# Stage boundaries of an eight-core encoder layer: order of tasks, of loads and of ACT work

### What is the reference?

```python
x = x + 0.5 * swiglu_ffn(rms_norm(x, ffn1_norm), ffn1_w_in, ffn1_w_out)     # "first FFN"
h = rms_norm(x, mix_norm); proj = h @ w_in                                  # uv, q, k, v, gates
u, va = split(gelu(uv))
a_out = u * (W_s @ rms_norm(va) + b)            # gating, 128-token chunks, 8 groups
w = softmax(q1 k1 + bias) - lam * softmax(q2 k2 + bias);  b_out = rms_norm(w @ v)
x = x + (g_a * (a_out @ w_proj_a) + g_b * (b_out @ w_proj_b)) @ w_out
x = x + 0.5 * swiglu_ffn(rms_norm(x, ffn2_norm), ffn2_w_in, ffn2_w_out)     # "second FFN"
x = rms_norm(x, final_norm)
```

### What does the change do?

Four things are changed. (a) For tile 0 the gating chain reads its own copy of the tile's input (`hb0`), starts once two K/V blocks are under way, and goes ahead of Q; the other blocks fill in behind. (b) In the second sequence Q is recorded ahead of the last eighth of the K/V tasks. (c) `second_begin` requests x ahead of its weights, holds its first norm back by 14 clock units and is listed ahead of `post_tasks(11)`. (d) In the first FFN's prologue the scale of a block is recorded behind the square of the next block, and `small_math` is cut in three: vector preparation in unit 7, matmuls (four banks) and the DRAM round trip in unit 9, the rest in unit 14.

```diff
+        hb0 = Alloc(hb0_off)("hb0", BF16, [8, 512])      # over obn and boT
...
 def first_begin():
                 rings[0] = Ring(range(3), pieces, fill)
+                parts = []
+                na(0, parts)
                 for b in range(8):
-                    na(b)
+                    if b < 7:
+                        na(b + 1, parts)
+                    parts[b]()                # the scale, norm_a's second half
                     if b + 3 < 8:
                         nload(b + 3)
...
 def second_begin():
-                rings[0] = Ring(range(2), pieces, fill)
                 for b in range(3):
                     nload(b)
+                rings[0] = Ring(range(2), pieces, fill)
                 wout_load(0, 6)
                 wout_load(6, 5)
-                tasks = []
+                come = Task(0.0, lambda: None, [])
+                tasks = [come]
...
-                    ta = Task(0.0, do_na, [(norms[-1], 3.0)] + ([(loaded[-2], None)] if len(loaded) > 1 else []) if norms else [])
+                    ta = Task(0.0, do_na, [(come, 14.0)] + ([(norms[-1], 3.0)] if norms else [])
+                              + ([(loaded[-2], None)] if len(loaded) > 1 else []))
...
-                            if u == 8:
+                            if u == 7:
+                                small_rb()
+                            if u == 9:
+                                small_strips()
+                            if u == 14:
                                 small_math()
...
-            def pre_tasks(t):
+            def pre_tasks(t, uv_first=()):
...
-                        cell["h"] = hring.get(t)
+                        cell["h"] = hring.get(t) if t else 0
...
-                last = [(rel, 0)]
+                last = list(uv_first) or [(rel, 0)]
...
             banks[0] = all_banks
+            if not record:
+                A("sp", lambda e: e.dma_start(out=hb0.rearrange("p k t -> p (k t)"), in_=hTd.ap()[0]), reads=[("hTd", 0)],
+                  writes=["hb0"], dma_ch="hb0")
             kv = kv_tasks(0, 4)
-            qt, uv, end = pre_tasks(0)
-            n = len(kv) * 3 // 4
-            qt[0].deps.append((kv[n - 6], None))
-            run_tasks(kv[:n] + qt + uv + kv[n:], clock)
+            qt, uv, end = pre_tasks(0, [(kv[12], 0.0)])
+            qt[0].deps.append((end, 6.0))
+            run_tasks(kv[:18] + uv + qt + kv[18:], clock)
             attention(0, 4, [])
             kv = kv_tasks(4, 8)
             qt, uv, end = pre_tasks(4)
-            run_tasks(kv + qt, clock)
+            n = len(kv) * 7 // 8
+            qt[0].deps.append((kv[n - 6], None))
+            run_tasks(kv[:n] + qt + kv[n:], clock)
             attention(4, 8, uv)
-            run_tasks(post_tasks(11, [], []) + ([] if record else f2_begin()), clock)
+            run_tasks(([] if record else f2_begin()) + post_tasks(11, [], []), clock)
```

More of the change, by code:

```diff
@@ L431, in build_program @@
         wp = [tv("wp0", BF16, [4096])]
+        hb0_off = tv.off
         obn = tv("obn", BF16, [4, 512])
         boT = tv("boT", BF16, [4, 512])
+        assert tv.off == hb0_off + 8192
+        hb0 = Alloc(hb0_off)("hb0", BF16, [8, 512])
         AT = [tv("AT%d" % i, BF16, [4, 512]) for i in range(3)]
@@ L555, in rms_of, with norm_a @@
               reads=[key, "mhalf"], writes=[key])
-        def norm_a(src, src_res):
+        def norm_a(src, src_res, later=None):
             i = nblk[0]
@@ L564, in norm_a, with scale @@
             rms_of(src, src_res, D, 1.0 / 32.0, f_junk, "f_junk", ss, rs, key)
-            xn = f_xn[i % 2]
-            A("act", lambda e: e.mul(out=xn, in_=src, mul=rs), reads=[src_res, key], writes=["f_xn%d" % (i % 2)])
+            def scale():
+                xn = f_xn[i % 2]
+                A("act", lambda e: e.mul(out=xn, in_=src, mul=rs), reads=[src_res, key], writes=["f_xn%d" % (i % 2)])
+            if later is None:
+                scale()
+            else:
+                later.append(scale)
             return i
@@ L632, in nload, with na @@
                 loads[b] = x_load(src, b)
-            def na(b):
-                state[b] = norm_a(f_xb[loads[b]], "f_xb%d" % loads[b])
+            def na(b, later=None):
+                state[b] = norm_a(f_xb[loads[b]], "f_xb%d" % loads[b], later)
             def nb(b):
@@ L942, in get @@
                     if "h" not in cell:
-                        cell["h"] = hring.get(t)
+                        cell["h"] = hring.get(t) if t else 0
+                    if "q" not in cell:
                         cell["q"] = wring.get(Q_P)
-                    return (thT[cell["h"]], "thT%d" % cell["h"], wp[cell["q"]].rearrange("p (k c) -> p k c", k=8),
-                            "wp%d" % cell["q"])
+                    hT, hres = (thT[cell["h"]], "thT%d" % cell["h"]) if t else (hb0, "hb0")
+                    return hT, hres, wp[cell["q"]].rearrange("p (k c) -> p k c", k=8), "wp%d" % cell["q"]
                 tasks = []
@@ L965, in end @@
                     wring.release(cell["v"])
-                    hring.release(cell["h"])
+                    if t:
+                        hring.release(cell["h"])
                 end = Task(0.0, end, last)
                 tasks.append(end)
-                end.deps.extend((ch[4], 0) for ch in qk_done[-4:])
+                if not uv_first:
+                    end.deps.extend((ch[4], 0) for ch in qk_done[-4:])
                 return tasks[:nq], tasks[nq:], end
@@ L978, in mm @@
                 def mm(which, half):
-                    hT, hres = thT[cell["h"]], "thT%d" % cell["h"]
+                    hT, hres = (thT[cell["h"]], "thT%d" % cell["h"]) if t else (hb0, "hb0")
                     if j == 0:
@@ L1346, in small_loads, with small_rb @@
             load_gcol(2, "ffn2_norm")
-        def small_math():
+        def small_rb():
             for h in range(4):
@@ L1353, in small_math, with small_strips @@
                   reads=["s_rb", ("s_rbB", h)], writes=[("s_rbB", h)])
-                A("pe", lambda e, h=h: e.matmul(out=psbank(6 + (h % 2)), lhsT=s_rbB[0:32, h, :], rhs=s_oh[0:32, :],
+            A("dve", lambda e: e.tensor_copy(out=s_wb, in_=s_w), reads=["s_w"], writes=["s_wb"])
+        def small_strips():
+            for h in range(4):
+                A("pe", lambda e, h=h: e.matmul(out=psbank(4 + h), lhsT=s_rbB[0:32, h, :], rhs=s_oh[0:32, :],
                                                 start=True, stop=True),
-                  reads=[("s_rbB", h), "s_oh"], writes=[("ps", 6 + (h % 2))])
-                A("dve", lambda e, h=h: e.tensor_copy(out=s_g[:, h, :], in_=psbank(6 + (h % 2))),
-                  reads=[("ps", 6 + (h % 2))], writes=[("s_g", h)])
+                  reads=[("s_rbB", h), "s_oh"], writes=[("ps", 4 + h)])
+                A("dve", lambda e, h=h: e.tensor_copy(out=s_g[:, h, :], in_=psbank(4 + h)),
+                  reads=[("ps", 4 + h)], writes=[("s_g", h)])
             for h in range(4):
@@ L1365, in small_math @@
                   reads=[("gscr", h)], writes=[("s_T", h)], dma_ch=("gl", h))
+        def small_math():
             for res, t, f in ((("gq", 0), gq, 0.125), ("gbias", gbias, 0.5), ("gsgu", gsgu, 0.5),
@@ L1379, in small_math @@
             A("act", lambda e: e.activation(out=s_le, in_=s_ls, func=AF.Exp), reads=["s_ls"], writes=["s_le"])
-            A("dve", lambda e: e.tensor_copy(out=s_wb, in_=s_w), reads=["s_w"], writes=["s_wb"])
             for g in range(8):
```

### Where does the old version spend its time?

How to read it: one execution, slowest core, us unless ns; L and a number is a source line. 1 busy time by engine, 2 the same in 40 slices (tenths; PEclk the granted TensorE clock), 3 DMA queues, 4 the chain that set the end, 5 groups by cost and what they waited for, 6 DMA issues and landing times.

```text
span 5597.6 us, 91394 instructions; the slowest of 8 cores (5578.1 to 5597.6 us)
## 1 busy us (share of the span) xinstructions
PE 5276.1 (94%) x33523; PEld 2653.7 (47%) x34064; DVE 1883.6 (34%) x3290; ACT 2414.2 (43%) x2966; POOL 514.4 (9%) x864
## 2 busy tenths in 40 slices
PE   6999999999978999999999999999969999999999
PEld 2444444444435445445555555555534444444444
DVE  3222222222355444554343343442222222222222
ACT  2222322221247555377777777777733122121211
POOL 1110101100121000410010000000000000000000
PEclk9999999999989999999999999999989999999999
DMA  9773537652310333212212222222172232222222
GB/s 185 157 160 115 137 123 147 152 131 87 125 61 30 129 117 112 76 65 93 101 65 93 91 73 95 81 79 88 70 196 100 97 110 109 98 109 105 103 79 76
DMA packets 198998, 590.33 MB, mean 105 GB/s; under 512 B 45568, under 2 KB 99456, under 8 KB 167328
## 3 DMA queue, kind: packets, MB, share of 16 engines
q1 hardware_dynamic: 114528, 536.16, 27.2%
q0 software_dynamic: 84032, 48.27, 7.6%
HBM read 531.99 MB, written 125.83 MB: 118 GB/s over the span
## 4 chain that ended last, share of the span: by engine, by line
PE 88%; ACT 3%; issue 3%; DVE 3%; DMA 2%; POOL 1%; DVEq 0%; ACTq 0%; SPq 0%; POOLq 0%
PE ps L701 32%; PE ps L746 16%; PE ps L1217 10%; PE ps L789 7%; PE ps L1188 7%; PE ps L1076 6%; PE ps L1092 3%; PE ps L1117 3%; PE ps L1198 3%; ACT arena L1205 2%; PE ps L573 1%; DMA arena<-ffn_w_in 1%; PE ps L851 0%; DVE arena L1245 0%; DMA arena<-xin 0%
## 5 line engine op out<-in xcount | busy, mean ns | idle before, releaser
L701 PE MATMUL ps<-arena 128*128 128x512 bf16 x8262 | 1835.8, 380 | 26.2 <-DMA arena<-ffn_w_in 11.1
L1205 ACT ACTIVATE arena<-ps,arena 128x1024 bf16<-128x1024 f32 x1280 | 1367.6, 1117 | 436.2 <-PE ps L1188 232.7
L701 PEld LDWEIGHTS ps<-arena 128*128 128x128 bf16 x8448 | 825.3, 98 | 1000.2 <-issue 32.5
L746 PE MATMUL ps<-arena 128*128 128x512 bf16 x4140 | 909.2, 379 | 4.4
L706 DVE TENSOR_TENSOR arena<-ps,arena 128x512 bf16<-128x512 f32 x528 | 365.2, 692 | 1390.7 <-PE ps L701 1071.0
L1217 PE MATMUL ps<-arena 128*128 128x129 bf16 x10240 | 815.1, 222 | 10.5 <-DVE arena L1223 6.7
L704 ACT ACTIVATE arena<-ps 128x512 f32<-128x512 f32 x528 | 312.8, 594 | 1081.7 <-PE ps L701 1081.5
L1217 PEld LDWEIGHTS ps<-arena 128*128 128x128 bf16 x10240 | 612.3, 98 | 244.1 <-issue 229.0
L746 PEld LDWEIGHTS ps<-arena 128*128 128x128 bf16 x4224 | 411.8, 98 | 489.9
L550 ACT ACTIVATE arena<-arena 128x1024 bf16<-128x1024 f32 x192 | 202.7, 1056 | 972.5 <-DVE arena L549 953.2
L1188 PE MATMUL ps<-arena 64*128 64x512 bf16 x2560 | 505.2, 389 | 62.8 <-ACT arena L1205 52.2
(11 more groups left out here) (94 smaller groups left out, 3075.5 us busy)
## 6 DMA issues: line engine op xcount, KB each, us to landing
arena<-wscr SPq DMA_DIRECT2D x185, 1024.0 KB, 5.1
arena<-wscr SPq DMA_DIRECT2D x96, 768.0 KB, 4.6
arena<-xin SPq DMA_DIRECT2D x96, 512.0 KB, 7.5
arena<-x2d SPq DMA_DIRECT2D x96, 512.0 KB, 5.6
arena<-hTd SPq DMA_DIRECT2D x36, 1024.0 KB, 6.1
x1d<-arena SPq DMA_DIRECT2D x48, 512.0 KB, 2.6
arena<-x1d SPq DMA_DIRECT2D x48, 512.0 KB, 5.0
x2d<-arena SPq DMA_DIRECT2D x48, 512.0 KB, 2.8
```

The source lines that it names most:

```text
L701: A("pe", lambda e, k=k, w=w, col=col, bank=bank, c=c, t=t: e.matmul(out=psbank(bank), lhsT=w[:, k, col:col + 128], rhs=xnT[c % 2][:, k, t ...
L746: A("pe", lambda e, s=s, j=j, half=half, bank=bank: e.matmul(out=psbank(bank), lhsT=act_of(s)[:, j * 128:(j + 1) * 128], rhs=wout[:, s, ha ...
L1205: A("act", lambda e: e.activation(out=PT[slot], in_=PS[pi][:, :], func=AF.Exp, bias=bt[:, h:h + 1]), reads=[("ps", 2 * pi), ("ps", 2 * pi ...
```

### How long did it take before?

| | us |
|---|---|
| median of 3 (lowest, highest) | 5607.15 (5605.64, 6041.4) |
| profiled execution: its time; span of the slowest core | 5599.12; 5597.6 |
| PE busy in that span | 5276.1 (94%) |
| ACT, DVE, POOL busy | 2414.2, 1883.6, 514.4 |
| granted TensorE clock, mean of the slowest core | 0.981 |

### Did it help?

| | before | after |
|---|---|---|
| median of all 5, us | 5614.51 | 5564.62 |
| lowest, us | 5605.64 | 5554.76 |
| span of the slowest core, us | 5597.6 | 5553.2 |
| PE busy | 5276.1 (94%) | 5314.8 (96%) |

PE's busy time can't be compared: it is summed over 34,064 recorded matmuls after and 33,523 before, although both executed the same 34,064.

A forecast was written before the change was run, and what follows sets the result against it. PE is busy for 94% of the span, so only its idle time at the seams can move. 25 + 3 + 20 + 13 - 5 = 56 us, 9 held back, gives 5560 us, range 5535 to 5590.

The forecast's parts named there:

- The two large terms: Seam before the first sequence's attention, 25 us off; norm waits at the second FFN's start, 20 of 39.5 us off.
- the three small ones: Second sequence ending on a K chain, 3 us off; constants split up, 13 off; prologue scales behind squares, 5 lost.
- new waits: Whole kernel: 9 us of the summed 56 us gain held back for waits the change might newly cause.
- Gating beside the K/V blocks: First sequence's seam before attention: gating work fills its waits, leaving one K chain, some 10 us, as tail; 25 us off.
- "a few": End of the first sequence's seam: the copy of tile 0 may come late by a few us.
- The second FFN's norms: Second FFN's start: norm transposes stand in PE's order ahead of ready work; moving them takes off 20 of 39.5 us.
- The forecast's reservation: Second FFN: weight traffic stays, mix weights are waited for sooner, blocks 3 to 7 still reload through three buffers.
- The constants: First FFN, 80 to 100 us: split up, one vector burst of about 12 us remains, half hidden; 13 us off.
- Prologue norms: First FFN's prologue: scale 2 waits for block 3, load 5 leaves 4 to 5 us later, block 7 too; 5 us lost.
- the 8 us gain of the sum: First FFN's prologue: 13 us off for the split constants together with 5 us lost on the norms.
- Q ahead of the last K/V blocks of the second sequence: Second sequence's seam: it ends on a K chain in place of Q's; 3 us off.

### Why was the prediction right, and where a term was not?

The forecast was 5560 us, about 50 us less than before, and 5564.6 was measured. **The main cause is that work which another engine must first prepare no longer stands in TensorE's order where nothing can fill its wait.** It has two places, 21 and 19 us of a gain of 45 to 50. The two large terms were right; of the three small ones (3, 13 and -5 us) none shows in the total, and the forecast's 9 us held back "for new waits" covered that by luck.

**Gating beside the K/V blocks: right in what it fills, wrong in what is left.** The forecast took 25 us off for filling the serial gating chain's waits. The stretch from the first projection to the first attention matmul fell from 127.7 to 106.6 us, and with this part alone to 105.5. TensorE's waits for the gating chain fell from 24.3 to 0.7 us. What remains on core 0 is 9.0 us of waits for the K and Q chains (8.1 before) and 2.7 us for tile 0's copy, near the forecast's 10 and "a few". But the forecast had one K chain as the tail, and the trace has Q's four blocks there, with 7.1 of the 9.0 us. With the gating released seven K/V blocks later the stretch still took only 111.3 us, since Q, now behind the gating, fills too. The forecast had named only the K/V blocks as what fills.

**The second FFN's norms: right in size, and in the mechanism it named.** The forecast took 20 of 39.5 us. The norm transposes stood ahead of ready work and waited. The seam fell from 119.0 to 99.6 us; with this part alone to 101.9, and with this part but the weights still requested ahead of x to 103.9. So the later place of the norm blocks suffices for about 15 us, and the early request adds 2 to it; the early request without the later place was not tried. The later place took the norms out of the way on ScalarE too, which before had waited 13.95 us for x ahead of the mix's copies, and no run separates the two engines. The forecast's reservation came true in numbers: 5.8 us of waits for mix weights became 12.7. DMA is busy throughout there (share 1.02 and 1.04 from 4080 to 4120 us), and TensorE, no longer held, reaches the weights sooner. The Trainium skill ("PSUM — Partial Sum Buffer", section "Engine vs sequencer instructions") states that matmuls start and complete in program order, while a weight load may overlap matmuls in flight; by that rule ready matmuls cannot overtake a waiting transpose, and the 17.5 us wait before the change, with mix matmuls starting 0.2 us behind the transposes that had waited, agrees.

**The constants: a term three times too large.** The forecast took 13 us off, since splitting them up leaves one vector burst "of which two units of lookahead hide half" (a unit is one of the 44 steps of a chunk, sixteen matmuls long). From the first matmul to the transposes of unit 20 TensorE took 103.9 us before (103.0 to 104.3 in the four other kernels that leave the prologue as it was), 99.7 after, 98.7 with the whole prologue part alone and 101.1 with the change but the norms' old order: the split gained 3 to 5 us. Up to unit 12 the gain was larger than forecast: the transposes of that unit ran at 96.56 us instead of 117.98. TensorE's timeline, core 0, before:

```profile
117.98 0.61 PE L573 MATMUL ps<-arena 128*128 128x128 bf16 x8
...
132.24 0.61 PE L573 MATMUL ps<-arena 128*128 128x128 bf16 x8
```

and after:

```profile
96.56 0.61 PE L582 MATMUL ps<-arena 128*128 128x128 bf16 x8
...
110.64 5.30 PE L716 MATMUL ps<-arena 128*128 128x512 bf16 x16 [2.67 <-ACT arena L719]
115.77 0.61 PE L582 MATMUL ps<-arena 128*128 128x128 bf16 x8
...
128.75 6.54 PE L716 MATMUL ps<-arena 128*128 128x512 bf16 x23 [10.20 <-DVE arena L721]
```

The lead of 21.4 us at unit 12 is 16.5 at unit 16, and then come 10.2 us behind the vector burst. Four units later, at unit 20, the same transposes ran at 141 to 149 us after and at 142 to 147 before, over the eight cores: in absolute time the lead was gone (145.7 and 145.0 in the median), since the later start had taken 5 us of it. The burst runs from 110.98 to 128 us on the vector engine, 17 us where the forecast said 12. The evictions stand behind it, and TensorE waited for 10.2 of the 17.

A second wait was not in the forecast. The x reload of unit 9 is issued by SyncE behind the constants' DRAM round trip. ACT then waits for it, and so does the eviction that stands behind in ACT's order. SyncE after, core 0:

```profile
84.56 2.88 SPq L1390 DMA_DIRECT2D gscr<-arena  x4
92.86 3.16 SPq L1393 DMA_DIRECT2D arena<-gscr  x4
96.18 0.78 SPq L595 DMA_DIRECT2D arena<-xin  x1
```

and ACT after, core 0:

```profile
106.29 1.06 ACT L553 ACTIVATE arena<-arena 128x1024 bf16<-128x1024 f32 x1 [6.60 <-DMA arena<-xin]
...
109.70 0.58 ACT L719 ACTIVATE arena<-ps 128x512 f32<-128x512 f32 x1
```

SyncE issues nothing for 5.4 us while the round trip's stores land, then the reload takes 10.0 us more. The Trainium skill ("DMA: Bandwidth & Descriptors", section "Anatomy of one DMA — SWDGE (gpsimd) path") says, in its account of a DMA issued by gpsimd, that DMA engines do not wait on semaphores and that the wait is made on the issuing sequencer before dispatch. This DMA is issued by SyncE, and the gap on SyncE agrees.

**Prologue norms: right in the mechanism, and the price does not show in the total.** The forecast said that a scale behind the next block's square delays the reloads and loses 5 us. The first matmul came 4.9 us later. With that order taken back the norms' wait fell by 4.7 us on one core and the wait for the FFN's weights rose by 5.6; over four cores it rose from 2.3 to 7.7 us in the mean. The spans stayed where they were (median of a die's cores 5546.1 us, with the change whole 5544.3). An earlier start only reaches the weights sooner. Together with the constants, the whole prologue part alone took 5601.1 us beside 5598.0: zero in place of the 8 us gain of the sum.

**Q ahead of the last K/V blocks of the second sequence: the step that failed outright.** The forecast took 3 us, since the sequence was to end on a K chain in place of Q's. It does not: Q's four blocks come last before and after, and the seam took 148.0 us before and 148.1 after (147.7 to 148.2 in every other run). The edit gave nothing. The code ties Q's chains to the last K chains, wherever they stand in the list.

**The sum.** 56 us with 9 held back was near the truth because the two large terms were right (45 forecast, 40.5 measured), the prologue's 8 and the 3 of the second sequence came to nothing, and about 5 us came from attention itself (730.9 to 729.0 and 1721.8 to 1719.1 us), which no term named. With the gating part alone those stretches were some 4 and 3 us shorter, with the others about 2 at most; the tasks that fill attention are recorded by the clock that the seam leaves behind. That this is the reason is argued, not shown. The times of the parts run alone (19 to 22, 13 to 17 and -3 us) add up to less than the whole, but the first FFN varies by as much: with the second FFN's part alone it took 1460.7 us where it took 1452.3 before, though that part does not touch it.

### What carries over to other kernels?

A chain whose steps wait for one another belongs beside work that is ready, ahead of the end of a seam. On an engine that keeps its order, ask where a waiting instruction stands as well as when its data was requested: here a later place gave 15 us, and the earlier request 2 on top of it. A new place in a list changes nothing where a dependence still fixes the order, so look in the trace for which block really comes last. Before paying for an earlier start or an earlier finish in a stretch where the DMA engines are busy throughout, ask which transfer is waited for next, and how long a burst of small vector work will hold the evictions behind it.

### What was not expected of the hardware?

In one execution the eight cores' first FFN differed by up to 20 us (1438.5 to 1458.3 us after). Before the change the cores that took longest also waited longest for the first chunk's weights (3.0 to 13.4 us over the cores; none to 15.8 with the prologue part alone). All cores read the same weights while their DMA share is about 1.0 to 1.2. After the change it was something else: cores 0 to 3 took 1449.8 to 1458.3 us and never waited for those weights, while cores 4 to 7 waited up to 5.5 us and took 1438.5 to 1442.4. The granted clock of cores 0 to 3 averaged 0.96 to 0.97 from 140 to 400 us and 0.99 to 1.00 later in that stage, that of cores 4 to 7 0.99 to 1.00 and 1.00. In all four executions cores 0 to 3 had the lower clock (0.981 to 0.985 beside 0.987 to 0.989) and, in the median, the longer spans. The cause is open. The time of the slowest core contains it.

The granted clock fell at each seam, to a mean of 0.50 (the lower of its levels, 1.2 of 2.4 GHz) from 1620 to 1630 us before the change. The stall behind the vector burst did the same: on core 4, where TensorE had waited 10.2 us, the clock was 0.56 from 120 to 130 us, 0.93 in the next 10 us and 1.00 from 140 us on.
